# A two-layer encoder trunk: tiles in SBUF start 64 bytes higher, three statistics tiles share one

**Profile.** The page is one execution under the profiler, slowest core; times in us unless marked ns, Lnnn a source line. Parts: engine busy times, 40 slices in busy tenths (PEclk is TensorE's granted clock), DMA queues, the critical chain, the costliest instruction groups (busy, mean ns, idle before and its releaser), DMA issues.

```text
span 1568.6 us, 20453 instructions
## 1 busy us (share of the span) xinstructions
PE 1527.5 (97%) x6796; PEld 1224.9 (78%) x6796; DVE 1335.1 (85%) x1072; ACT 983.4 (63%) x814; POOL 204.0 (13%) x188
## 2 busy tenths in 40 slices
PE   7999998999999999999999999999999999999997
PEld 6777676777777888778888888888888888888775
DVE  6899878877779679998888888988988988888898
ACT  4554435343447556677777776777767776777674
POOL 0599700000020011001001001001001000000320
PEclk9999999999999979999999999999999999999998
DMA  9989735988865379999999999999999999999993
GB/s 340 390 310 353 259 129 180 362 281 283 292 234 174 121 262 361 391 342 380 375 352 377 373 363 366 377 359 365 379 360 369 381 353 367 382 365 357 389 387 131
DMA packets 238897, 508.71 MB, mean 324 GB/s; under 512 B 15494, under 2 KB 38150, under 8 KB 238728
## 3 DMA queue, kind: packets, MB, share of 16 engines
q1 hardware_dynamic: 233824, 491.52, 86.3%
q0 software_dynamic: 4448, 14.55, 2.7%
q10 hardware_dynamic: 584, 2.11, 0.3%
HBM read 502.12 MB, written 7.87 MB: 325 GB/s over the span
## 4 chain that ended last, share of the span: by engine, by line
PE 77%; DVE 8%; POOL 7%; ACT 3%; DMA 2%; issue 2%; SPq 1%; DVEq 0%; ACTq 0%; POOLq 0%
PE bank L2006 24%; PE bank L2008 23%; PE bank L2007 23%; DVE lo L1756 2%; PE bank L2430 2%; POOL proj L638 1%; POOL proj L637 1%; POOL ropet L634 1%; POOL ropet L633 1%; POOL ropet L635 1%; POOL proj L636 1%; DMA stage<-in_l_moe_w_up 1%; PE bank L2112 1%; DMA stage<-in_l_ret_w_in 1%; DVE lo L1233 1%
## 5 line engine op out<-in xcount | busy, mean ns | idle before, releaser
L1756 DVE TENSOR_TENSOR lo<-stage,hi 128x2048 fp32r<-128x2048 f32 x168 | 387.9, 2318 | 42.0 <-ACT hi L1091 41.4
L1091 ACT CAST hi<-stage 128x2048 fp32r<-128x2048 f32 x168 | 321.5, 1915 | 106.4 <-DMA stage<-in_l_moe_w_up 86.3
L2007 PE MATMUL bank<-lo,hg_hi 128*128 128x512 f32 x892 | 351.7, 394 | 0.0
L756 ACT CAST hi<-stage 128x2048 fp32r<-128x2048 f32 x68 | 129.8, 1912 | 111.6 <-PE bank L2008 94.6
L2007 PEld LDWEIGHTS bank<-lo,hg_hi 128*128 128x128 f32 x892 | 167.8, 188 | 37.0
L1756 DVE TENSOR_TENSOR lo<-stage,hi_h 128x2048 fp32r<-128x2048 f32 x56 | 128.3, 2292 | 62.4 <-ACT hi_h L1091 62.1
L2006 PE MATMUL bank<-hi,hg_hi 128*128 128x512 f32 x448 | 177.1, 395 | 0.8 <-DVE lo L1756 0.8
L1233 DVE TENSOR_TENSOR lo<-stage,hi 128x2048 fp32r<-128x2048 f32 x68 | 157.2, 2313 | 24.1 <-ACT hi L756 18.0
L2008 PE MATMUL bank<-hi,hg_lo 128*128 128x512 f32 x448 | 177.2, 395 | 0.0
L2007 PE MATMUL bank<-lo,eaT_hi 128*128 128x512 f32 x448 | 177.2, 395 | 0.0
L2006 PE MATMUL bank<-hi,hT_hi 128*128 128x512 f32 x400 | 164.6, 412 | 2.5 <-DVE hT_lo L1288 2.3
(11 more groups left out here) (367 smaller groups left out, 2804.4 us busy)
## 6 DMA issues: line engine op xcount, KB each, us to landing
stage<-in_l_moe_w_gate SPq DMA_DIRECT2D x224, 512.0 KB, 4.9
stage<-in_l_moe_w_up SPq DMA_DIRECT2D x224, 512.0 KB, 5.2
stage<-in_l_moe_w_down SPq DMA_DIRECT2D x224, 512.0 KB, 4.9
ada_w<-in_l_ada_w SPq DMA_DIRECT2D x40, 1024.0 KB, 6.1
stage<-in_l_ret_w_in SPq DMA_DIRECT2D x48, 512.0 KB, 8.4
stage<-in_l_ffn_w_gate SPq DMA_DIRECT2D x22, 512.0 KB, 7.8
stage<-in_l_ffn_w_up SPq DMA_DIRECT2D x22, 512.0 KB, 8.6
stage<-in_l_ffn_w_down SPq DMA_DIRECT2D x22, 512.0 KB, 7.6
```

The lines of the kernel that those rows point to most:

```text
L756: nc.scalar.copy(hi_of(b), stage[:, b % RING, :]).then_inc(hi_done, 1)
L1091: nc.scalar.copy(hi_e(b), stage[:, b % RING, :]).then_inc(hi_done, 1)
L1756: nc.vector.tensor_tensor(lo[:, b % RING, :], stage[:, b % RING, :], hi_e(b).bitcast(F32), ALU.subtract).then_inc(lo_done, 1)
L2007: mm(dst_ap, a_hi, w_lo, start=False, stop=False)
```

**Old kernel.**

| | before |
|---|---|
| time, median of 3 runs (lowest, highest) | 1569.9 us (1568.56, 1570.94) |
| span of the profiled execution | 1568.6 us |
| TensorE matmuls busy | 1527.5 us, 97% |
| VectorE busy | 1335.1 us, 85% |
| ScalarE busy | 983.4 us, 63% |
| GpSimd busy | 204.0 us, 13% |
| HBM over the span | 325 GB/s |
| chain of waits that ended last | TensorE 77%, VectorE 8%, GpSimd 7%, ScalarE 3%, DMA 2% |

**Reference program.**

```python
for i in range(2):
    mod = silu(c) @ ada_w + ada_b
    sh1, sc1, g1, sh2, sc2, g2 = jnp.split(mod, 6, axis=-1)
    h = modulate(rmsnorm(x, n1), sh1, sc1)
    m = retention_mixer(h, ...) if i == 0 else gqa_mixer(h, ...)
    x = x + g1[:, None, :] * m
    h = modulate(rmsnorm(x, n2), sh2, sc2)
    # layer 0: dense SwiGLU of width 2816; layer 1: 8 experts of width 3584, top 2 for each token
    f = swiglu(h, ...) if i == 0 else moe_swiglu(h, ...)
    x = x + g2[:, None, :] * f
return modulate(rmsnorm(x, final_norm_g), fsh, fsc)
```

**Modification.**

`base` goes up by 64 bytes, and with it all that `sb` places before the statistics: `stage`/`lo`, `hi`, `ada_w`, `ada_b`, `ada_acc`, `mods`, `xs`, `hs`, `normg`, `cst`, `cact`. The three statistics tiles of two words, each rounded up to 32 bytes, become three rows of one tile of six words, rounded up to 32 bytes. The tiles from `warm` on and the shared region at `R` therefore keep their addresses. The new assertion states the remainder of the shared region's start.

```diff
-        base = (nc.sbuf_base + 31) // 32 * 32
+        base = (nc.sbuf_base + 31) // 32 * 32 + 64
...
-        ssq = sb("ssq", [TT])
-        root = sb("root", [TT])
-        rstd = sb("rstd", [TT])
+        nstat = sb("nstat", [3, TT])
+        ssq, root, rstd = (nstat[:, i, :] for i in range(3))
...
         R = top[0]
         KW = 256
+        assert (base + 4 * R) % 128 == 64
```

**After the run.** The edit saved 1.2% of the run time.

The changed kernel takes 1550.2 us (median of 4 runs, 1547.7 to 1552.3), the kernel before 1569.6 us beside it. The ratio is 0.9877, with a 95% interval of 0.9863 to 0.9891: 19.4 us less. The profiled execution has a span of 1549.5 us, against 1568.6.

The account below looks back on a forecast made before the run. The prediction took TensorE to pace the deciding 850 us expert stage, with transfers close behind. From an estimated matmul gain of 2 us at most it took about 1 us, giving 1569 us, range 1557 to 1582.

Parts of the forecast that it names:

- the path is TensorE's: Expert stage of 850 us: TensorE, busy 848.18 us, sets the pace; the load queue waits 487.3 us for it, transfers close behind.
- nothing but the cost of an access can change: Whole kernel: no instruction, wait, transfer or byte added or removed; the three statistics tiles carry nothing; only access cost can differ.
- the kernel before already showed both alignments: Loads at remainders 64 and 0 both reach 387 GB/s; matmuls with hi_r and hi take 394 and 395 ns.
- 2 us at most: Expert stage: TensorE's 1 ns in 395, on 3786 matmuls at 0.22 us, gains an estimated 2 us at most; about 1 taken.
- The other side: Expert-stage transfers: 2 KB rows straddle one more memory line, lose about 3%, up to 25 us, to 1595 us; slower: chance 0.23.
- VectorE's 19 ns: VectorE's subtraction takes 2287 ns with hi_r (remainder 64), 2306 with hi (0); the 19 ns were called off the path.

**Why the prediction was wrong.**

The measured time is 1550.2 us, 19.4 us below the time before; the forecast was 1569 us, with 1557 as its lower bound.

**The cause.** TensorE starts its matmuls of 512 columns every 227.4 ns instead of every 232.9, because the distance between the tile that it streams (the weight ring and the weights' high parts) and the tile that it holds stationary (activations in the region shared by the stages) went from 64 bytes off a multiple of 256 to a multiple of 256. The change got this by moving the ring up by 64 bytes with the shared region in its place. With the three statistics tiles merged alone, the ring in its place and the shared region 64 bytes lower, the kernel took 1548.3 us. With the ring up by 32 bytes instead of 64, which leaves the distance 32 bytes off, it took 1570.2 us, and with a distance 128 bytes off a multiple of 256, 1565.7 us. With the two stationary tiles of the experts' gate and up products moved (and, beside them, only small tiles that no such matmul reads), the pace of exactly those products fell from 233.0 to 228.3 ns, the down products stayed at 233.7 (233.5 before), and the kernel took 1563.4 us.

**That the path is TensorE's: right, though not for the whole gain.** From 650 to 1500 us the load queue waits 485.4 us for TensorE after, 487.3 before, and shorter steps of TensorE did shorten the kernel, by 19.4 of some 32 us.

**That nothing but the cost of an access can change: right.** The instructions are the same, and the statistics tiles carry no time of their own: with them merged and the ring 32 bytes up the kernel took 1570.2 us.

**That the kernel before already showed both alignments, so that their difference could be read off: the step that failed.** It compared tiles by the remainder modulo 128 of their own address: `hi_r`, the one high part that lies in the shared region (64), against `hi`, which lies behind the ring (0). What counts is the distance between the streamed and the stationary operand. In the kernel before, two of three matmuls of a unit with `hi_r` had the good distance already, as they stream `hi_r`; the third streams `lo`, the low part in the ring. The evidence was there in a weakened form. The prediction took one of three groups, 394 against 395 ns, and that number is a modelled length. The group high x low showed 390 against 395 (kernel before, 650 to 1500 us; `hg` is the stationary tile):

```profile
L2008 PE MATMUL bank<-hi,hg_lo 128*128 128x512 f32 x385 | 152.3, 395 | 0.0
...
L2008 PE MATMUL bank<-hi_r,hg_lo 128*128 128x512 f32 x195 | 76.1, 390 | 0.0
```

The starts give a pace of 230.0 ns for `hi_r` against 233.0 for `hi`: 3 ns in 233, where the prediction took 1 in 395. The full effect, with `lo` at the good distance too, is 6.3 ns. A unit that mixes good and bad distances does not simply average them: with the `hg` tiles moved, `lo` had the good distance and `hi_r` the bad one, and that unit's pace was 233.2 ns, no better than with none good.

**The size: 2 us at most against 32 us.** The estimate was 1 part in 395 of a pace of 0.22 us, some 0.6 ns, on 3786 matmuls of the experts' stage, and half of that was taken. It should have been about 5.5 ns on all 5832, the dense stages among them.

**Of 32 us, 19.4 arrive.** By the starts, the experts' stage (first matmul against `hg`, the gathered rows, to the last of the kernel) got 14.0 us shorter, 987.0 to 973.0: its regular steps together got 22.3 us shorter, while its longer steps and those at transposes and gathers got 8.3 us longer. Before the experts 5.1 us arrive of some 10 (1800 of the matmuls x 5.5 ns). The transfers' share went from 1.00 to 1.01 at 375 GB/s after 369, and the loads of the up weights take 5.7 us to land after 5.2. That the faster TensorE now meets the transfers more often is the likely reason of the 8.3 us; no run isolates it. Two of the waits of TensorE's matmuls in the experts' stage, after (columns: us, times, longest; "issue" means that the profile shows nothing waited for). Before, the first kind was 1.9 us and the second was absent. Together they grew by 4.5 of the 8.3 us:

```profile
PE bank L2430 <- DVE eact L1811: 3.3, 5, 0.8
PE bank L2006 <- issue: 3.1, 4, 2.0
```

**The other side, rows that straddle memory lines and cost the transfers 3%: did not happen.** From 650 to 1500 us the transfers delivered 375 GB/s after and 369 before. With the ring at its old address and the same fast matmuls it was 375 GB/s too, so the ring's start does not show in the rate. The 3% were an estimate that no run bears out.

**VectorE's 19 ns: off the path, as said, but not due to the address.** VectorE's subtraction with `hi_r` is still the shortest, 2285 ns against 2291 to 2322 with the others, where all high parts have one remainder.

On contention, the Trainium skill (SBUF — State Buffer, Who interferes with whom) states that TensorE's two read ports, one for the moving operand and one for the weight load, are independent, and that TensorE never waits on anyone. Here the measurement decides: the two reads are not free of each other, since the pace of one stream changed by some 5 ns (233.0 to 228.3) when the stationary tile's address did. No run here tests waits of TensorE on another engine's reads. That transfers do not matter to the pace the traces do show: it is the same to within 0.5 ns in stages with few and with many. Through what part of the memory the two reads meet, no run here shows.

**What to carry to other kernels.**

Where matmuls follow each other without a gap and each loads new stationary weights, look at the distance between the addresses of the moving and the stationary tile, and try to make it a multiple of 256 bytes: a pad or a merged small tile ahead of one of the two is the whole price. This was measured for 128x512 matmuls in fp32r in one kernel, where TensorE set the pace and 19.4 of 32 us arrived. Read the pace from the starts of consecutive matmuls, not from their modelled length: 230 against 233 ns for two tiles of the kernel before showed what 394 against 395 hid. An address matters in relation to the other operands of the instruction, so compare pairs, not single tiles.

**What the hardware showed that was not expected.**

- The pace of a 128x512 fp32r matmul after a weight load depends on the distance between its two SBUF tiles: 226.7 ns at a distance of 0 modulo 256, 232.3 at 128, 233.0 at 64, 233.4 at 32. Whether it is 0 or 256 modulo 512 made no difference: in both fast kernels the ring's distance from `hg` is 256 modulo 512 and that of `hi_r` is 0, and the steps from one product of `hi_r` with `hg` to the next are 226.7 ns as well.
- In the kernel before three quarters of the steps are near 231 or 236 ns, and they alternate. In the kernel after 83% are 226 or 227.
- A fast pace takes some steps to settle. The unit with `hi_h` has a pace of 230.0 ns in both fast kernels, although its distance is a multiple of 256 too, and it is always the first after small matmuls (transposes in 54 of 55 rounds). After the change its steps behind the long first one begin near 231, 234, 236 and 225 ns (medians of the rounds), and the last two are 227. So its address doesn't keep it slow. Why the start is uneven is open.
